# Layer 1's scatter of a pass's bf16 parts placed between the next pass's gate and up projections

### Which function is being tuned?

```python
x = x + hier_moe(rms_norm(x, g), ...)
# in hier_moe
for g in range(N_EXPERT_GROUPS):
    gate = jnp.einsum('td,edf->tef', t, w_gate[g])
    up = jnp.einsum('td,edf->tef', t, w_up[g])
    hid = jax.nn.silu(gate) * up * combine[:, g, :, None]
    out = out + jnp.einsum('tef,efd->td', hid, w_down[g])
```

### What was edited?

For layer 1 and all quads but the last, the scatter of the previous pass's result is called between the gate and the up projection. It was called behind the up projection, ahead of the next gather.

```diff
@@ -2048,14 +2048,14 @@
                         project_pair(q, 0, gate_done, n + l + 1)
                         if l == 1:
                             pe.wait_ge(y1_ready, n)
+                            if not closing:
+                                scatter_parts(m0 + p)
                         project_pair(q, 2, gu_done)
                         if closing:
                             scatter_parts(m0 + p, (0,))
                             turn_hid(n, True)
                             scatter_parts(m0 + p, (1,))
                         else:
-                            if l == 1:
-                                scatter_parts(m0 + p)
                             pe.wait_ge(sel_ready, 2 * n + 4 * l + 4)
                             gather(range(4))
                             turn_hid(n)
```

### Where does the old version spend its time?

How to read it: one execution, slowest core, us unless ns; L and a number is a source line. 1 busy time by engine, 2 the same in 40 slices (tenths; PEclk the granted TensorE clock), 3 DMA queues, 4 the chain that set the end, 5 groups by cost and what they waited for, 6 DMA issues and landing times.

```text
span 776.6 us, 16131 instructions
## 1 busy us (share of the span) xinstructions
PE 684.2 (88%) x6382; PEld 398.9 (51%) x6382; DVE 292.9 (38%) x771; ACT 248.7 (32%) x587; POOL 35.1 (5%) x36
## 2 busy tenths in 40 slices
PE   6899999999868678587999999899989999994995
PEld 4788454565424434244444544555655655652552
DVE  6899922251101001011330635745333433331334
ACT  6588614342101011011402223443323322331224
POOL 1580000000000000000000000000000000000000
PEclk9999999999988888899999999999999999997899
DMA  8547449859999999999990674058999932999991
GB/s 227 170 149 264 108 162 424 359 221 424 419 423 419 422 420 421 420 422 404 381 363 1 223 273 154 1 214 328 422 419 423 420 160 105 423 419 421 419 380 55
DMA packets 64478, 238.43 MB, mean 307 GB/s; under 512 B 21776, under 2 KB 23968, under 8 KB 39840
## 3 DMA queue, kind: packets, MB, share of 16 engines
q1 hardware_dynamic: 63520, 237.36, 77.5%
q10 hardware_dynamic: 896, 0.22, 0.1%
HBM read 235.47 MB, written 2.10 MB: 306 GB/s over the span
## 4 chain that ended last, share of the span: by engine, by line
PE 53%; SPq 17%; DMA 12%; DVE 9%; ACT 5%; issue 2%; DVEq 0%; ACTq 0%
SPq L448 14%; PE ps L2007 12%; PE ps L2111 10%; PE ps L1915 6%; PE ps L2071 6%; PE ps L1987 5%; DMA ring<-in_moe_w_up 4%; DMA hT<-in_moe_w_up 4%; DMA ring<-in_moe_w_down 3%; PE ps L2027 3%; SPq L446 3%; PE ps L2174 2%; PE ps L2185 2%; ACT work L785 2%; PE ps L2083 1%
## 5 line engine op out<-in xcount | busy, mean ns | idle before, releaser
L2007 PE MATMUL ps<-ring,work 128*32 128x256 f32 x1504 | 126.4, 418 | 35.5 <-DMA ring<-in_moe_w_gate 12.7
L2007 PEld LDWEIGHTS ps<-ring,work 128*32 128x32 f32 x1504 | 71.0, 120 | 77.8 <-issue 57.9
L2007 PE MATMUL ps<-work 128*32 128x256 f32 x864 | 91.4, 414 | 19.1 <-DMA ring<-in_moe_w_up 5.9
L1498 DVE TENSOR_TENSOR work<-ps,work 128x256 f32<-128x256 f32 x21 | 12.9, 613 | 192.6 <-PE ps L2007 192.6
L2007 PEld LDWEIGHTS ps<-work 128*32 128x32 f32 x864 | 49.6, 119 | 50.7 <-issue 34.4
L2071 PE MATMUL ps<-ring,work 128*32 128x512 f32 x464 | 70.7, 611 | 5.4 <-issue 4.3
L1987 PE MATMUL ps<-work,xr 128*128 128x128 bf16 x736 | 66.4, 219 | 0.6 <-DVE work L1406 0.6
L1987 PE MATMUL ps<-work 128*128 128x128 bf16 x368 | 63.9, 219 | 0.0
L1987 PEld LDWEIGHTS ps<-work,xr 128*128 128x128 bf16 x736 | 57.5, 98 | 9.3 <-issue 4.1
L1915 PE MATMUL ps<-ring,work 128*128 128x512 f32 x128 | 57.0, 597 | 1.6 <-ACT work L846 1.1
L2111 PE MATMUL ps<-ring,hT 128*128 128x512 f32 x128 | 56.7, 595 | 0.4 <-ACT hT L667 0.4
(11 more groups left out here) (346 smaller groups left out, 1049.8 us busy)
## 6 DMA issues: line engine op xcount, KB each, us to landing
ring<-in_moe_w_down SPq DMA_DIRECT2D x22, 2048.0 KB, 24.4
ring<-in_moe_w_gate SPq DMA_DIRECT2D x21, 2048.0 KB, 19.8
ring<-in_moe_w_up SPq DMA_DIRECT2D x16, 2048.0 KB, 29.6
work<-in_moe_w_up SPq DMA_DIRECT2D x12, 2048.0 KB, 19.9
work<-in_moe_w_gate SPq DMA_DIRECT2D x9, 2048.0 KB, 29.0
work<-in_moe_w_down SPq DMA_DIRECT2D x8, 2048.0 KB, 23.1
ring<-in_ssm_w_glu SPq DMA_DIRECT2D x4, 2048.0 KB, 8.9
ring<-in_attn_w_qkv SPq DMA_DIRECT2D x4, 2048.0 KB, 26.9
```

The costliest lines, as they stand in the source:

```text
L2007: ins = mm(ps[s, 6 + j // 2, 0:256], xg[:, k, s], pairs[slots[e // 2]][e % 2][:, k, :], start=(k == 0), stop=(k == KD - 1))
```

### How long did it take before?

| What | before |
|---|---|
| median of three runs | 777.31 us |
| the profiled execution | 778.46 us |
| its span | 776.6 us |
| PE busy in the span | 684.2 us (88%) |
| DVE / ACT busy | 292.9 us / 248.7 us |
| scatter L2027, 168 matmuls, busy | 38.9 us |
| PE waits of layer 1's projections for DMA (L2007, L2071) | 6.2, 4.0, 1.8, 1.1 and 1.1 us |
| 617.4 to 633.8 us: PE busy, DMA | 16.40 of 16.40 us, 290 GB/s |
| 633.8 to 650.0 us: PE busy, DMA | 16.20 of 16.20 us, 0 GB/s |
| 666.3 to 682.8 us: PE busy, DMA | 16.50 of 16.50 us, 419 GB/s |
| 699.0 to 717.0 us: PE busy, DMA, granted clock | 8.28 of 18.00 us, 421 GB/s, 0.77 |
| 717.0 to 733.0 us: PE busy, DMA, granted clock | 15.61 of 16.00 us, 421 GB/s, 0.83 |
| 733.0 to 749.2 us: granted clock | 1.00 |

### Faster or slower?

New time over old: 1.0030, so close to no change.

The changed kernel takes 779.60 us in the median of 20 runs (778.52 to 782.40), the kernel before 777.31 us in the median of its own 20 (775.28 to 779.57). The ratio is 1.0030 with a 95% interval of 1.0017 to 1.0042: a loss of 2.3 us (1.3 to 3.3 us). It is small but clear of zero.

A forecast was written before the change was run, and what follows sets the result against it. TensorE bounds the kernel from 581 to 683 us, the weights' transfers from about 685 to 717 us. Stalls of 1.0 + 0.25 us less 3.2 us for the hidden scatter give about 2.0 us less: 775.3 us, range 772.8 to 778.2 us.

The forecast's parts named there:

- The bound by turns: TensorE without a gap from 581 to 683 us, then weights' transfers at 421 GB/s from about 685 to 717 us.
- The stall of a steady pass: Scatter waits for the last bf16 part: 0.25 us in each of four passes, 1.0 us at the landing; 0.25 behind.
- The late release of the up weights' buffers: Up weights' places come free 2.7 us later; queue still has over 3 us of transfers in hand, counted as nothing.
- The hidden scatter: Scatter runs in TensorE's 3.96 us wait for up weights: 2.7 us less at full clock; 3.2 us with clock effect.
- The clock: Work in the wait may bring full clock back sooner, shortening the 6.13 us up projection by up to 2.6 us.
- The rival named in the forecast: Scatter crosses the wait at half clock, delays up projection; passes stall 0.5 us: near 779.0 us, no own chance given.

### Why was the prediction wrong?

The forecast was 775.3 us, a gain of 2.0 us; measured was a loss of 2.3 us, 779.60 us, outside the range of 772.8 to 778.2 us.

**The main cause of the outcome.** The experts are worked through in eight quads of four, each in one or more passes. With the scatter between gate and up, each pass that TensorE alone bounds takes 16.73 in place of 16.33 us. Four of them lie ahead of the point at which a freed buffer lets the weights' transfers start again, and that run of transfers starts 1.45 us later for it. With the new order in the first five quads alone the kernel lost 1.6 us (ratio 1.0021, interval 1.0003 to 1.0039), and in its trace the up weights of the seventh quad were used 1.49 us later. The scatter that the change hides behind a wait didn't pay for this: with the new order in the sixth and seventh quad alone the time was 777.02 us against 777.23 us before, no difference that can be measured. That leaves 0.7 us of the 2.3 us, within the noise of these runs; a slower down projection, told below, may be in it.

**The bound by turns, and the start of the transfers: right.** The forecast had steady passes first and a run of transfers without pause behind them, and that a delay of the first reaches the landings in full. The run started 1.45 us later in the changed kernel, and the up weights of the seventh quad were used 1.2 to 1.6 us later.

**The stall of a steady pass, 0.25 us: the term was too small, and its reason only partly right.** It took the whole cost from the wait for the last of the three bf16 parts that the scatter reads. Put into the middle of the up projection, where the parts are ready, the scatter still made a pass 0.26 us longer, and only 0.14 us more came with the wait. What the term left out is this cost without a wait. The new order has two more changes in a pass between the f32 projections in column tiles (128*32) and bf16 work in full tiles; in the gather, 0.11 us of it is seen behind f32 work in column tiles (1.45 us) and not behind f32 work in full tiles (1.34 us), so the type alone isn't it; for the rest the cause is likely and not shown. With both, the passes ahead of the transfers' start cost 1.45 us and the one behind 0.4 us, together 1.9 us where the forecast had 1.25.

**The late release of the up weights' buffers, counted as nothing: right.** With the old order, and only the signal that the up projection is done given 2.7 us later, the kernel took 777.40 us against 777.23 us (interval 0.9982 to 1.0013).

**The hidden scatter, 3.2 us less: the step that failed.** The scatter did run in the wait for up weights, at the full clock, and the up projection behind it was fast, 3.57 in place of 6.13 us. But the forecast, which counted 3.2 us for the scatter in the wait and the clock together, ended its path at the up projection and left out that the same queue, at some 420 GB/s, still had the down weights of the quad to bring. The two units of down weights behind the up weights, 4 MB, take 10 us at that rate (an estimate), and in the three traces with the scatter moved in this quad the down projection started 10.1 to 10.2 us behind the start of up, each time when its weights landed. In the trace before it had started 11.9 us behind it. So the room was 1.8 us, less where the clock had been better (11.1 us and 0.9 us), and the rest came back as a wait of 3.3 us for down weights that had not been there. The Trainium skill, "DMA: Bandwidth & Descriptors", section "Bandwidth", has 425 GB/s for a transfer of 16 MB on one core; the 417 to 423 GB/s in these stretches, with units of 2 MB one behind the other, agree with it.

**The clock, up to 2.6 us back: right for one instruction group, wrong for the path.** The forecast had the work in the wait bring the full clock back sooner and shorten the up projection. TensorE did have the full clock there, but in both profiles of the changed kernel the down projection behind the new wait ran at the low level of 1.2 GHz for part of the time (granted 0.68) and took 5.34 in place of 3.64 us. That lost some 1.7 us on the path in these two traces and would explain why the whole change measured 2.3 us and its two halves 1.6 and 0 us; the intervals of these three also allow that the halves simply add. With the sixth and seventh quad alone changed, the same wait of 3.2 us left the clock full (3.64 us at a granted 1.00), so when it falls stays open.

**The rival named in the forecast.** It had the loss at 779.0 us, near what came, but by a scatter at half clock that pushes the up projection back and a stall of 0.5 us. The scatter took its usual time and pushed nothing; the loss came from the longer passes and from the down weights.

In sum, for the two traces of the changed kernel against the one of before, from layer 1's first gather to the last scatter: 1.2 to 1.6 us later at the up projection, 1.7 us gained to the down projection, 2.25 us lost behind it, which makes 1.7 and 2.2 us; the runs have 2.3 us (1.3 to 3.3).

### What carries over to other kernels?

Work moved into a wait for a transfer pays only up to the next landing of the same queue. Where the queue runs at its full rate, compare the distance between two landings with that between their two uses before counting the work as hidden: here it was 10.1 against 11.9 us, and 2.7 us of work fetched at most 1.8. And ask what the new place costs in the passes that don't wait: work of another form put between two projections took 0.26 us a pass here, more than the 0.15 us of the wait for the data that one looks at first, and a few tenths in passes ahead of a reload reach every landing behind it.

### What did the runs show of the hardware?

A group of 12 bf16 matmuls in full tiles, put between f32 projections in 128*32 tiles in place of next to other bf16 matmuls in full tiles, cost 0.26 us more a pass with nothing to wait for (16.59 against 16.33 us over six passes). A half of the bf16 gather took 1.45 us behind f32 work in 128*32 tiles, with 0.41 us without a weight load ahead of it, and 1.34 us behind f32 work in full tiles, with none.

The same wait did not always end in the low clock. In three profiles the wait for down weights was 3.2 to 3.3 us, behind like work of TensorE: twice, with the whole change, the down projection took 5.34 us (granted 0.68), once, with the scatter moved in the sixth and seventh quad alone, 3.64 us (granted 1.00).
